# Three FFN weight blocks of an eight-core encoder layer, fetched in three pieces by two issuing engines

### What does this kernel compute?

```
D_MODEL = 1024; SEQ = 512; FFN_HIDDEN = 4 * D_MODEL
        x = x + merged @ w_out[l]
        h = rms_norm(x, norm2_g[l])
        x = x + jnp.square(jax.nn.relu(h @ w_ff1[l])) @ w_ff2[l]
    return rms_norm(x, final_norm_g)
```

### What was edited?

Blocks 48, 52 and 56, the first of `ff1_1`, `ff1_2` and `ff1_3`, are no longer asked for by SyncE in one transfer. GpSimd, behind its inverse root for the retention norm, waits until the block's buffer is free and asks for the first 4 rows and the next 108 rows; SyncE, at its old place in the order, asks for the last 16 rows. Each piece has a semaphore of its own, and TensorE waits for all three. The other 73 blocks, and the bytes in total, are as they were.

```diff
+BY_POOL = [STAGES[f"ff1_{j}"][0] for j in range(1, FF_GROUPS)]
+FEW, MANY = 4, 108
+
+def landings(n):
+    return sum(b % RING == n % RING and b not in BY_POOL for b in range(n + 1))
...
+        few_in, many_in, last_in = ({n: sem(f"{w}_in{n}") for n in BY_POOL} for w in ("few", "many", "last"))
...
+                    if n in BY_POOL:
+                        sp.dma_start(ring[n % RING][FEW + MANY:, :], stream[n][FEW + MANY:, :]).then_inc(last_in[n], 16)
+                        continue
                     whole = D if n == BLOCKS - 1 else BLOCK
                     sp.dma_start(ring[n % RING][:, 0:whole], stream[n][:, 0:whole]).then_inc(raw_in[n % RING], 16)
...
             def block_in(n):
-                pe.wait_ge(raw_in[n % RING], 16 * (n // RING + 1))
+                if n in BY_POOL:
+                    pe.wait_ge(few_in[n], 16)
+                    pe.wait_ge(many_in[n], 16)
+                    pe.wait_ge(last_in[n], 16)
+                else:
+                    pe.wait_ge(raw_in[n % RING], 16 * landings(n))
                 return ring[n % RING]
...
             pool.wait_ge(var_set, 1)
             inv_sqrt(ret_rstd[:, :], ret_var[:, :], 2).then_inc(rstd_set, 1)
+            for n in BY_POOL:
+                pool.wait_ge(block_used, used_count(n - RING))
+                slot = ring[n % RING]
+                pool.dma_start(slot[0:FEW, :], stream[n][0:FEW, :]).then_inc(few_in[n], 16)
+                pool.dma_start(slot[FEW:FEW + MANY, :], stream[n][FEW:FEW + MANY, :])\
+                    .then_inc(many_in[n], 16)
```

### Where does the old version spend its time?

How to read it: one execution, slowest core, us unless ns; L and a number is a source line. 1 busy time by engine, 2 the same in 40 slices (tenths; PEclk the granted TensorE clock), 3 DMA queues, 4 the chain that set the end, 5 groups by cost and what they waited for, 6 DMA issues and landing times.

```text
span 265.9 us, 3421 instructions; the slowest of 8 cores (261.2 to 265.9 us)
## 1 busy us (share of the span) xinstructions
PE 212.3 (80%) x1190; PEld 117.5 (44%) x1190; DVE 73.0 (27%) x146; ACT 56.8 (21%) x96; POOL 13.2 (5%) x23
## 2 busy tenths in 40 slices
PE   0739989999799999999999879668766566666571
PEld 0628865352796334997873454222212122211120
DVE  0466778844537100231710401101010100000002
ACT  2564626743645241010000001000000000000002
POOL 2102005301000000000100000000000000000001
PEclk9988999999999999999999999999999999999978
DMA  5999999999999999999999999999999999999901
GB/s 145 296 296 364 317 358 325 340 343 333 348 337 304 333 348 330 344 344 348 334 348 342 346 340 344 313 320 351 335 356 318 346 338 349 343 350 343 286 37 39
DMA packets 12808, 83.95 MB, mean 316 GB/s; under 512 B 1572, under 2 KB 1910, under 8 KB 3192
## 3 DMA queue, kind: packets, MB, share of 16 engines
q1 hardware_dynamic: 12648, 83.72, 93.8%
q10 hardware_dynamic: 144, 0.02, 0.1%
HBM read 83.47 MB, written 0.26 MB: 315 GB/s over the span
## 4 chain that ended last, share of the span: by engine, by line
DMA 50%; PE 41%; DVE 3%; issue 2%; ACT 1%; SPq 1%; POOLq 0%; DVEq 0%; ACTq 0%
DMA ring<-in_stream 50%; PE bank L351 13%; PE bank L391 6%; PE bank L392 6%; PE bank L393 5%; PE bank L424 4%; PE bank L480 3%; PE bank L367 2%; PE bank L469 1%; DVE wk_lo L840 1%; ACT wk_hi L673 1%; SPq L295 1%; DVE decay L901 1%; DVE far L899 0%; DVE near L900 0%
## 5 line engine op out<-in xcount | busy, mean ns | idle before, releaser
L351 PE MATMUL bank<-ring,hidT 128*64 128x512 f32 x128 | 32.4, 629 | 17.5 <-DMA ring<-in_stream 17.5
L351 PE MATMUL bank<-ring,h2T 128*64 128x512 f32 x128 | 30.8, 601 | 12.4 <-DMA ring<-in_stream 12.3
L351 PE MATMUL bank<-ring,h_near 128*64 128x512 f32 x160 | 34.9, 593 | 0.0
L351 PEld LDWEIGHTS bank<-ring,hidT 128*64 128x64 f32 x128 | 9.6, 142 | 39.7 <-issue 39.7
L351 PEld LDWEIGHTS bank<-ring,h2T 128*64 128x64 f32 x128 | 9.3, 136 | 30.5 <-issue 30.5
L351 PEld LDWEIGHTS bank<-ring,h_near 128*64 128x64 f32 x160 | 11.3, 137 | 21.8 <-issue 21.6
L391 PE MATMUL bank<-hr_hi,wk_hi 128*128 128x512 f32 x32 | 13.2, 414 | 5.0 <-DVE wk_lo L840 5.0
L1094 DVE TENSOR_SCALAR relu<-bank 128x512 f32<-128x512 f32 x4 | 2.8, 692 | 43.1 <-PE bank L351 43.1
L1115 DVE SCALAR_TENSOR_TENSOR x<-bank,inv_ms,x 128x256 f32<-128x256 f32 x2 | 0.9, 479 | 49.9 <-PE bank L351 49.9
L840 DVE SCALAR_TENSOR_TENSOR wk_lo<-ring,params,wk_hi 128x512 fp32r<-128x512 f32 x16 | 11.5, 750 | 10.3 <-ACT wk_hi L673 9.9
L673 ACT ACTIVATE wk_hi<-ring,params 128x512 fp32r<-128x512 f32 x16 | 11.1, 719 | 14.1 <-PE bank L393 8.1
(11 more groups left out here) (175 smaller groups left out, 297.6 us busy)
## 6 DMA issues: line engine op xcount, KB each, us to landing
ring<-in_stream SPq DMA_DIRECT2D x75, 1024.0 KB, 24.2
x_nat<-in_x_rot SPq DMA_DIRECT2D x4, 512.0 KB, 8.4
mem_nat<-in_mem SPq DMA_DIRECT2D x2, 512.0 KB, 27.1
ring<-in_stream SPq DMA_DIRECT2D x2, 512.0 KB, 28.0
grp<-in_grp SPq DMA_DIRECT2D x1, 256.0 KB, 24.6
out<-y SPq DMA_DIRECT2D x2, 128.0 KB, 1.8
cos<-in_cos_table SPq DMA_DIRECT2D x1, 128.0 KB, 14.3
sin<-in_sin_table SPq DMA_DIRECT2D x1, 128.0 KB, 16.0
```

Of the source, the lines that this page charges most:

```text
L351: last = pe.matmul(dst[half * TOK:(half + 1) * TOK, :], lhs(k), w[:, c:c + HALF], start=k == 0, stop=k == 2 * count - 1)
```

### How fast was the old version?

| | |
|---|---|
| time, median of 3 runs | 265.6 us (264.47 to 269.08) |
| the profiled execution: its time, and the span of its slowest core | 267.4 us, 265.9 us |
| spans of the eight cores | 261.2 to 265.9 us |
| busy share of the span: TensorE, VectorE, ScalarE, GpSimd | 80%, 27%, 21%, 5% |
| moved by the core's 16 DMA engines | 83.95 MB, mean 316 GB/s |
| granted TensorE clock, mean of the span | 0.984 |

### What was predicted before the run?

Weight bytes were taken to bound the kernel, with GpSimd's setup hidden; relieving a lagging engine would buy about 1 us of at most 1.6 us: 265.6 - 1.0 = 264.6 us, between 261.6 and 267.4 us.

### Faster or slower?

Change in run time: +1.2%.

| | before | changed |
|---|---|---|
| time, median | 266.35 us (264.47 to 269.08, 4 runs) | 270.86 us (267.71 to 274.6, 4 runs) |
| ratio to the kernel before, 95% interval | | 1.0124 (1.0079 to 1.0168) |
| profiled execution: time, spans of the eight cores | 267.4 us, 261.2 to 265.9 us | 267.71 us, 263.2 to 266.2 us |

In two of the four executions of the changed kernel the cores of one die ran at a lower granted clock (0.86 to 0.87) and took longer, 273.48 and 274.6 us; the ratio leaves such executions out. It is the figure to go by: 1.24% slower, 3.3 us of 266.35 us. That is within 2%, but clearly not faster.

What follows compares the result with a forecast made beforehand.

Steps and rivals of the forecast that it cites:

- what bounds the kernel: Weight bytes where the change acts: 160 to 244 us, 16 DMA engines always busy at 339 GB/s, TensorE working 58.0 of 84 us.
- no earlier landing helps: In the weight stream, a faster start of any one block was said to give nothing.
- the change moves no byte less: Premise for the weight stream: bytes stay the same, so only how evenly the 16 engines finish can change.
- likeliest case: At the stream's end, uneven pieces may relieve a lagging engine: about 1 us faster, 265.6 - 1.0 = 264.6 us.
- mixing two requesters: Loss of 0.7 us from two requesters, added to 2.3 us for extra rows in the forecast of 268.6 us.
- adverse case: Uneven pieces add 49 KB to engines already ending last, 2.3 us, plus 0.7 us for two requesters: 268.6 us.
- the gain of about 1 us from unequal pieces: At the stream's end, pieces of 4 and 108 rows load engines unequally and may relieve one that lags: about 1 us.
- perfect balance: All 16 engines finishing evenly: stream ends at 252.2 us instead of 253.8 us, worth 1.6 us at most.

### Why was the prediction wrong?

The prediction was 264.6 us, 1 us faster, between 261.6 and 267.4 us. Measured: 270.86 us, by the ratio 1.24% slower (0.79 to 1.68%), 3.3 us.

**Main cause, shown.** The three blocks were cut into pieces that don't span all 128 rows (4, 108 and 16), and with such pieces the packets on the 16 DMA engines take longer. In the changed kernel the median GpSimd packet of 8 KB took 0.48 to 0.49 us on each core, and the rate over 150 to 200 us fell from 336.8 to 317.1 GB/s on the mean of the cores: 0.99 MB short, 2.9 us, of which 0.4 us came back by 250 us. With the three blocks asked for by GpSimd whole, in one transfer of 128 rows each, the median packet took 0.309 us, the rate was 337.8 GB/s and the ratio to the kernel before 1.0014 (0.9982 to 1.0045): the loss is gone, and the second queue and the early landing are still there. With 112 of the rows asked for by GpSimd in one transfer, and 16 by SyncE, it was 1.0092 (1.0057 to 1.0127), at 320.8 GB/s. With pieces of 112 and 16 rows asked for by SyncE alone the ratio was 1.038, and the rate fell to 195 to 215 GB/s in the worst stretches; with the cut made by columns instead, also by SyncE, it was 1.0056.

**Right: what bounds the kernel.** It was said that weight bytes bound it and that no earlier landing helps. That is what the runs showed: with whole blocks asked for by GpSimd the transfers landed 11.8 us after the request, against 24 us in the kernel before, and the time didn't move beyond its interval.

**Wrong, the step that failed: the rate was held fixed.** From "the change moves no byte less" it was concluded that only the evenness of the 16 engines could change. But the cut by rows changed more here than how many rows each engine gets: it also changed how long each packet took. The sum had no term for it in its likeliest case, and 0.7 us for "mixing two requesters" in its adverse one, which stood at 268.6 us in all. In the trace the fall of the rate was worth 2.9 us over 150 to 200 us. No row gave the 0.7 us, and mixing was not the cause: with whole blocks from a second queue the time was as before.

**Wrong: the gain of about 1 us from unequal pieces.** Nothing of it can be seen. The unequal shares themselves were never observed, since no row shows single engines. The idle time of the 16 engines in the last 15 us before the last weights land (15 us less the packets' busy time over 16, from the single packets of the traces) was 3.0 us on the mean of the cores before and 2.9 us after; it differs between cores from 1.4 to 4.8 us before. With GpSimd's piece made 112 rows, which divide by 16, that idle time was 3.5 us and the ratio 1.0092 (1.0057 to 1.0127), against 1.0124 with 4 and 108 rows: no gain of the uneven cut that the intervals would show. An attempt at the same relief without GpSimd (4, 60 and 64 rows by SyncE) took 5.1% longer and so can't answer; what a relief alone is worth stays open.

**The adverse case had nearly the right size, by luck.** It gave 3.0 us slower, where 3.3 us were measured, but it blamed rows added to engines that end last. With 112 rows by GpSimd, which divide by 16, 0.9% was lost too, so that is not the main cause; and the loss lies between 150 and 200 us, not at the end.

**Ruled out as causes.** GpSimd as the one who asks: with ScalarE asking for the 112 rows the rate fell as far, to 318.8 GB/s (ratio 1.0052, 1.0018 to 1.0087). TensorE's wait of 5.79 us and its drop to 1.2 GHz: with whole blocks by GpSimd it waited for up to 4.8 us and dropped to the same level, the mean granted clock of the cores was as low (0.961 against 0.963, where it was 0.980 before), and the time was as before. TensorE has room for this, since before the change it worked only 58 of the 84 us from 160 to 244 us. From 100 us on its waits for weights add up to 30.7 us in the changed kernel and 31.3 us in the kernel before (slowest core of each): they moved, but did not grow.

**Open: why a piece of fewer rows is slow.** The Trainium skill, "SBUF — State Buffer", section "Door 1: The DMA port swizzle", says that a row's partition number decides which of 16 DMA ports of the buffer it uses, eight partitions to a port. "DMA: Bandwidth & Descriptors" in the Trainium skill, section "The descriptor swizzle", says that in a transfer of 128 partitions each engine writes a port of its own. Engines that meet at a port when the rows are divided otherwise would fit what was measured: all engines busy, packets longer, and lower rates when SyncE asks for the pieces one after the other (195 to 215 GB/s) than when they are fetched beside whole blocks (243 to 276 GB/s). But no run here shows ports or single engines, and the order in which rows are read from device memory may change with the cut as well. It is a reading that fits, not one that is shown. Nor did a run vary the row count of a piece by itself, or where in the buffer a piece starts.

### What carries over to other kernels?

Where a kernel is bound by its weight stream, keep every transfer at 128 rows, as long as no run of your own says otherwise; if a block has to be cut, try columns first (0.6% lost here, both halves by SyncE) and not rows (3.8% for 112 and 16 rows of the same three blocks of 76, by SyncE). Before hoping for better balance from odd row counts, look at GB/s beside the DMA share in the stretch where they are fetched: a share of 1 with a lower rate means that packets take longer, and here that cost more than the 1.6 us that the prediction gave perfect balance. And a wait of TensorE in such a stretch was a symptom here: count bytes per microsecond, not the wait.

### What did the runs show of the hardware?

- The engines' busy share says nothing of their speed: over stretches of 3 to 5 us it was 1.00 at 341 GB/s and at 270 (changed kernel), and 1.02 at 195 (112 and 16 rows by SyncE).
- Two queues served together cost nothing that the interval would show (ratio 1.0014, 0.9982 to 1.0045): GpSimd's whole blocks went at 0.309 us a packet (median) beside SyncE's, at 337.8 GB/s over 150 to 200 us.
- The same cut costs more on SyncE's own queue. Pieces of 112 rows on a second queue, beside whole blocks, cost 0.9% (GpSimd) and 0.5% (ScalarE), with 16 rows by SyncE; both pieces on SyncE's queue cost 3.8%. Why isn't shown.
- A request on a second queue overtakes: 864 KB from GpSimd landed after 13.0 us while SyncE's blocks took 24.3 us, and TensorE waited up to 5.79 us for the blocks overtaken. Overtaking alone had no effect on the end: with whole blocks it is there too (11.8 us), and the ratio is 1.0014.
